# Front of a hybrid layer: modulation tables on TensorE in column groups and in two halves, late modulation rows in a ring of three buffers

### Which function is being tuned?

```python
# D_MODEL 1024, SEQ 512, CTX_LEN 256, N_MOD 6; all float32
silu_c = jax.nn.silu(c)                       # (1, 1024)
silu_cc = jax.nn.silu(c_ctx)                  # (1024,)
sh1, sc1, gt1, sh2, sc2, gt2 = split(silu_c @ ada_w + ada_b, N_MOD)      # ada_w (1024, 6 * 1024)
csh1, csc1, *_ = split(silu_cc @ ada_w + ada_b, N_MOD)
hc = modulate(rmsnorm(ctx, norm1_g), csh1, csc1)      # modulate(h, shift, scale) = h * (1 + scale) + shift
out_c, rwkv_s, mlstm_s = token_mixer(hc @ w_in, rwkv0, mlstm0, lp, False, False)
hx = modulate(rmsnorm(x, norm1_g), sh1, sc1)
out_x, _, _ = token_mixer(hx @ w_in, rwkv_s, mlstm_s, lp, True, True)
x = x + gt1 * out_x
x = x + gt2 * peer_ffn(modulate(rmsnorm(x, norm2_g), sh2, sc2), ...)
return rmsnorm(x, final_g)
```

### What was edited?

The fourth modulation tile goes to PE as well, so that no row of the first modulation is left to DVE. The weight is padded to 32 columns, and the four matmuls of k, k+1, k+2, k+3 go to four groups of 32 columns of the array; a small matrix sums the groups while the rows are turned. Tiles 0 and 2 give the channels of the first four blocks, tiles 1 and 3 those of the last four: scaling, split and the first two projection tiles run in two halves, with tiles 1 and 3 multiplied between them. The context's loads have their own semaphore, and the tokens are loaded ahead of the tables. The ring of late rows has three buffers, a tile has three rows instead of four, and the scaling of the near rows stands between the second and the third.

```diff
@@ -129,9 +129,11 @@
 PER = MOD_W // P
 LAG = 3
 LATE = (MOD_TILES - MOD_FIRST) * PER
-LATE_EACH = 4
-ORDER = (0, 2, 1)
-R_TILE = 3
+LATE_EACH = 3
+LATE_RING = 3
+ORDER = (0, 2, 1, 3)
+MOD_HALF = KT // 2
+ADA_COLS = 32
 
 
 def consts_of(b):
...
@@ -172,14 +173,15 @@
         h, xx = b.h, b.xx[:, :, 0:TX]
         xc = b.fC[:, 0:KT, :]
         ada = (b.fX[:, 0:KT, :], h[:, :, H_COL:H_COL + MOD_W])
-        silu_c = sb("silu_ctx", [P, D])[:]
-        junk = h[:, 0:D // TC, H_CTX:H_CTX + TC]
-        row = sb("mod_row", [2, len(ORDER), MOD_W])
+        silu_wide = sb("silu_wide", [P, KT, ADA_COLS])
+        group_sum = sb("mod_group_sum", [P, 2])
+        row = sb("mod_row", [P, len(ORDER), MOD_W])
         extra = sb("own_ring", [P, 2, KT, P])
         fold = sb("own_fold", [P, TO])
         flat_v = b.vM[:].rearrange("p n h v -> p (n h v)")
         sq = flat_v[:, 0:4 * (TX + TC)].rearrange("p (s n t) -> p s n t", s=2, n=2)
-        late = flat_v[:, 0:2 * D].rearrange("p (s d) -> p s d", s=2)
+        third = sb("late_row", [P, D])
+        late = [flat_v[:, 0:D], flat_v[:, D:2 * D], third[:]]
         rs2 = flat_v[:, 2 * D:2 * D + H_ALL - TC]
 
         sq2 = [ada_rows[k][:, 0:H_ALL - TC] for k in range(2)]
...
@@ -188,7 +190,7 @@
         ps_c = [psum(f"ps_pc{k}", [P, 512]) for k in range(2)]
         ps_row = [psum(f"ps_row{k}", [P, MOD_W]) for k in range(2)]
         ps_b = psum("ps_bc", [P, 2, 512])
-        ps_mod = ps_c[1]
+        ps_mod = ps_b[:, 1]
         own_rows = ada_rows[1][:, 0:len(OWN_RAW) * P]
         b.gate_parts = ada_rows[0][:, 0:TX + TC]
         parts_x, parts_c = ps_x[:, 1], ps_row[1][:, 0:TC]
...
@@ -238,17 +240,17 @@
             sp.dma_start(b.ident[:], a["ident"]).then_inc(small_in, 16)
             sp.dma_start(g1[:], a["norm1_g"]).then_inc(small_in, 16)
             sp.dma_start(bias[:], a["ada_b"]).then_inc(small_in, 16)
-            sp.dma_start(ada[0], a["ada_w"][ORDER[0]]).then_inc(ada_in[0], 16)
+            sp.dma_start(group_sum[:], a["mod_group_sum"]).then_inc(small_in, 16)
             sp.dma_start(xx, a["x_slots"]).then_inc(x_in, 16)
-            sp.dma_start(xc, a["ctxT"]).then_inc(x_in, 16)
-            sp.dma_start(ada[1], a["ada_w"][ORDER[1]]).then_inc(ada_in[1], 16)
+            sp.dma_start(xc, a["ctxT"]).then_inc(ctx_in, 16)
+            for k in range(2):
+                sp.dma_start(ada[k], a["ada_w"][ORDER[k]]).then_inc(ada_in[k], 16)
             for k in range(2):
                 sp.dma_start(ring[:, k], a["w_rw"][k]).then_inc(ring_in[k], 16)
 
-            sp.wait_ge(ada_mm, 1)
-            sp.dma_start(ada[0], a["ada_w"][ORDER[2]]).then_inc(ada_in[0], 16)
-            for r in range(PER):
-                sp.dma_start(ada_rows[r][:], a["ada_rows"][r]).then_inc(row_in[r], 16)
+            for k in range(2):
+                sp.wait_ge(ada_mm, k + 1)
+                sp.dma_start(ada[k], a["ada_w"][ORDER[2 + k]]).then_inc(ada_in[k], 16)
             sp.dma_start(h[:, :, H_NEAR:], a["x_near"]).then_inc(near_in, 16)
             for dst, src in ((cw, "conv_r"), (cs, "conv_slots"), (co, "conv_own"), (cq, "conv_q"), (edges, "near_rows")):
                 sp.dma_start(dst[:], a[src]).then_inc(conv_in, 16)
...
@@ -259,23 +261,23 @@
                 sp.wait_ge(w_lo[k], 1)
                 sp.dma_start(ring[:, k], a["w_rw"][2 + k]).then_inc(ring_in[k], 16)
 
-            sp.wait_ge(ada_mm, 2)
+            sp.wait_ge(ada_mm, len(ORDER))
             sp.dma_start(h[:, :, H_COL:H_NEAR], a["x_col"]).then_inc(near_in, 16)
 
             def late_row(n):
-                if n >= 2:
-                    sp.wait_ge(late_done, n - 1)
-                sp.dma_start(late[:, n % 2], a["ada_rows"][PER + n]).then_inc(late_in[n % 2], 16)
+                if n >= LATE_RING:
+                    sp.wait_ge(late_done, n - LATE_RING + 1)
+                sp.dma_start(late[n % LATE_RING], a["ada_rows"][n]).then_inc(late_in[n % LATE_RING], 16)
 
 
             sp.wait_ge(root_done, 3)
-            for n in range(2):
+            for n in range(LATE_RING):
                 late_row(n)
-            done = 2
+            done = LATE_RING
             for t in range(4, n_tiles):
-                ahead = [n for n in rows_of[t - 4] if n + 2 < LATE]
+                ahead = [n for n in rows_of[t - 4] if n + LATE_RING < LATE]
                 for n in ahead:
-                    late_row(n + 2)
+                    late_row(n + LATE_RING)
                     done += 1
                 if t < SPLIT_TILES + MK_TILES:
                     sp.wait_ge(w_lo[t % 2], (t - 2) // 2 + 1)
...
@@ -306,14 +308,14 @@
                     g.tensor_tensor(b.fX[:, t], b.fX[:, t], tmp[t % 2][:, n], ALU.add).then_inc(conv_done, 1)
                     g.wait_ge(conv_done, 2 * t + n + 1)
 
+            g.memset(silu_wide[:], 0.0).then_inc(padded, 1)
+            for k in range(2):
+                g.memset(tmp[k], 0.0).then_inc(blank, 1)
             for t in range(2):
                 rest(t)
 
-            g.wait_ge(small_in, 64)
+            g.wait_ge(small_in, 80)
             g.tensor_tensor(fold[:], b.ident[:, 0:TO], b.ident[:, TO:P], ALU.add).then_inc(folded, 1)
-            g.wait_ge(scaled, 1)
-            for k in range(2):
-                g.memset(tmp[k], 0.0).then_inc(blank, 1)
             for t in range(2, 4):
                 rest(t)
             for t in range(SPLIT_TILES):
...
@@ -342,25 +344,26 @@
                     act.wait_ge(w_lo[k], t // 2)
                 act.activation(wh[:, k], ring[:, k], ACT.Copy).then_inc(w_hi[k], 1)
 
-            act.wait_ge(x_in, 32)
+            act.wait_ge(x_in, 16)
             for p in range(pairs):
                 if p >= 2:
                     act.wait_ge(sum_mm, p - 1)
                 for lo, hi in halves:
+                    if p == 0 and lo:
+                        act.wait_ge(ctx_in, 16)
                     src = (xc if lo else xx)[:, 2 * p:2 * p + 2]
                     m = act.activation(sq[:, p % 2, :, lo:hi], src, ACT.Square)
                 m.then_inc(sq_done, 1)
-            copy_row(0)
             act.wait_ge(sum_mm, pairs)
 
             act.activation(rs[:, 0:TX], ps_x[:, 0], ACT.Ln, bias=b.eps[:, 0:1], scale=1.0 / D).then_inc(root_done, 1)
             act.activation(rs[:, TX:], ps_c[0][:, 0:TC], ACT.Ln, bias=b.eps[:, 0:1], scale=1.0 / D).then_inc(root_done, 1)
             act.wait_ge(root_done, 2)
             act.activation(rs[:], rs[:], ACT.Exp, scale=-0.5).then_inc(root_done, 1)
+            copy_row(0)
             copy_row(1)
             for t in range(2):
                 round_weights(t)
-            copy_row(2)
 
             def high(j):
                 act.wait_ge(scaled, 2 * j + 2)
...
@@ -376,6 +379,9 @@
                 act.activation(c, c, ACT.Identity, bias=b.mod[:, j, 1:2]).then_inc(h_done, 1)
 
             for j in range(KT):
+                if j == MOD_HALF:
+                    copy_row(2)
+                    copy_row(3)
                 high(j)
                 if j >= 2:
                     whole(j - 2)
...
@@ -444,38 +450,41 @@
         @block.tensor
         def _(pe):
             pe.wait_ge(silu_done, 1)
-            pe.wait_ge(small_in, 64)
-            for s, bank in enumerate((ps_b, ps_x)):
-                for k in range(KT):
-                    mm = pe.matmul(bank[:, k // 4, k % 4 * P:(k % 4 + 1) * P],
-                                   b.silu_c[:, k, s:s + 1].to_broadcast([P, P]), b.ident[:], start=True, stop=True)
-                mm.then_inc(bc_mm, 1)
+            pe.wait_ge(small_in, 80)
+            for k in range(KT):
+                mm = pe.matmul(ps_b[:, k // 4, k % 4 * P:(k % 4 + 1) * P],
+                               b.silu_c[:, k, 0:1].to_broadcast([P, P]), b.ident[:], start=True, stop=True)
+            mm.then_inc(bc_mm, 1)
 
             def multiply(n):
+
                 pe.wait_ge(ada_in[n % 2], (n // 2 + 1) * 16)
                 if n >= 2:
                     pe.wait_ge(row_out, n - 1)
                 for k in range(KT):
-                    mm = pe.matmul(ps_row[n % 2][0:2, :], b.silu_c[:, k, :], ada[n % 2][:, k, :],
-                                   start=(k == 0), stop=(k == KT - 1))
+                    q = k % 4 * ADA_COLS
+                    mm = pe.matmul(ps_row[n % 2][q:q + ADA_COLS, :], silu_wide[:, k, :], ada[n % 2][:, k, :],
+                                   start=(k < 4), stop=(k >= KT - 4), tile_position=(0, q))
                 mm.then_inc(ada_mm, 1)
 
-            multiply(0)
-            pe.wait_ge(bc_out, 2)
+            def turn(first):
+
+                for n in (first, first + 1):
+                    pe.wait_ge(row_out, n + 1)
+                    for q in range(PER):
+                        o = 2 * (ORDER[n] * PER + q)
+                        mm = pe.matmul(ps_mod[:, o:o + 2], row[:, n, q * P:(q + 1) * P], group_sum[:], start=True, stop=True)
+                mm.then_inc(turned_mm, 1)
+
             for p in range(pairs):
```

(118 more changed lines are left out.)

### Where does the old version spend its time?

One profiled execution on the slowest core, in us unless ns is written; L12 is line 12 of the kernel. 1 busy time (PEld: TensorE's weight loads), 2 busy tenths in 40 slices (PEclk: granted clock), 3 DMA queues, 4 the chain that ended last, 5 costly groups with the idle time before them and its releaser, 6 DMA issues. The chain is left out here.

```text
span 951.0 us, 16829 instructions; the slowest of 8 cores (934.4 to 951.0 us)
## 1 busy us (share of the span) xinstructions
PE 697.4 (73%) x6710; PEld 411.0 (43%) x6710; DVE 511.7 (54%) x1077; ACT 260.0 (27%) x598; POOL 347.4 (37%) x365
## 2 busy tenths in 40 slices
PE   5869886595999978488888888767750657666665
PEld 3248765354346425377666676653330211111111
DVE  1397668722753579566675655524348743333443
ACT  0534242111311487233333323313410210110111
POOL 0033545210020007455544533320004667676740
PEclk9879998888897997699998876958885797989898
DMA  8972665514420440400000000009608799999991
GB/s 230 336 196 77 208 203 176 199 46 151 153 61 1 146 165 26 177 2 3 2 2 2 1 2 2 1 17 328 254 13 287 231 329 309 330 318 325 327 336 45
DMA packets 38302, 143.07 MB, mean 150 GB/s; under 512 B 6424, under 2 KB 7960, under 8 KB 35296
## 3 DMA queue, kind: packets, MB, share of 16 engines
q1 hardware_dynamic: 19808, 75.11, 24.1%
q0 software_dynamic: 18432, 67.12, 21.4%
HBM read 141.95 MB, written 0.26 MB: 150 GB/s over the span
## 5 line engine op out<-in xcount | busy, mean ns | idle before, releaser
L2748 PE MATMUL ps_y<-v_rows,weighted_token_of 128*64 128x512 f32 x256 | 134.6, 662 | 101.4 <-DMA v_rows<-in_v,slot_expert 42.2
L2703 DVE SCALAR_TENSOR_TENSOR u_rows<-u_rows,h_rows 128x1024 f32<-128x1024 f32 x64 | 78.0, 1229 | 105.3 <-DMA u_rows<-in_u,slot_expert 67.6
L2748 PEld LDWEIGHTS ps_y<-v_rows,weighted_token_of 128*64 128x64 f32 x256 | 33.6, 148 | 202.0 <-issue 155.2
L2694 POOL DMA_INDIRECT u_rows<-in_u,slot_expert x64 | 73.8, 1152 | 97.7 <-DVE slot_expert L2636 68.6
L1142 POOL TENSOR_TENSOR lm<-lt,rwkv_masks 128x256 f32<-128x256 f32 x85 | 61.4, 731 | 117.7 <-PE ps_rs L1233 63.7
L2694 POOL DMA_INDIRECT v_rows<-in_v,slot_expert x64 | 66.9, 1046 | 40.6 <-PE ps_y L2748 21.5
L632 DVE SCALAR_TENSOR_TENSOR vM<-vM,silu_x 128x1024 f32<-128x1024 f32 x32 | 54.0, 1708 | 28.9 <-DMA vM<-in_ada_rows 28.8
L300 POOL TENSOR_TENSOR win_lo<-win_ring,win_hi 128x1024 fp32r<-128x1024 f32 x9 | 23.6, 2623 | 100.9 <-ACT win_hi L343 100.9
L1189 ACT ACTIVATE xd<-ps_rs 128x256 f32<-128x256 f32 x85 | 32.7, 384 | 101.2 <-PE ps_rs L1233 83.5
L1233 PE MATMUL ps_rs<-ti,lm 64*64 64x64 f32 x1088 | 48.5, 241 | 9.5 <-DVEq L1479 5.4
L1233 PE MATMUL ps_rs<-xd,td 64*64 64x64 f32 x1088 | 47.8, 234 | 9.4 <-DVE td L1480 3.4
(11 more groups left out here) (478 smaller groups left out, 1453.1 us busy)
## 6 DMA issues: line engine op xcount, KB each, us to landing
vM<-in_ada_rows SPq DMA_DIRECT2D x32, 512.0 KB, 4.1
wide<-in_w_wide SPq DMA_DIRECT2D x8, 2048.0 KB, 13.4
gate_w<-in_w_wide SPq DMA_DIRECT2D x10, 1024.0 KB, 6.7
win_ring<-in_w_rw SPq DMA_DIRECT2D x14, 512.0 KB, 5.8
fX<-in_ada_w SPq DMA_DIRECT2D x2, 2048.0 KB
x_slots<-in_x_slots SPq DMA_DIRECT2D x1, 2048.0 KB, 17.6
h_f<-in_ada_w SPq DMA_DIRECT2D x1, 2048.0 KB
ada_row<-in_ada_rows SPq DMA_DIRECT2D x4, 512.0 KB
```

The costliest lines, as they stand in the source:

```text
L2694: g.indirect_dma_start(out=rows[:, s % ring], out_offset=None, in_=table, in_offset=by).then_inc(arrived[s % ring], 16)
L2703: v.scalar_tensor_tensor(out=u[:, s % RU], in0=u[:, s % RU], scalar=1.0, in1=b.h2_rows[:], op0=ALU.mult, op1=ALU.mult, accum_out=dots[:, s ...
L2748: mm = pe.matmul(ps_y[k][0:TO, :], lhs[:, s // GROUP % 2, s % GROUP], vv[:, s % RV, k * (D // 2):(k + 1) * (D // 2)], start=(s == 0), stop ...
```

### How fast was the old version?

| | before |
|---|---|
| time, median of 3 | 949.67 us (949.2 to 950.74) |
| the profiled execution | 952.81 us; span of its slowest core 951.0 us, of the eight 934.4 to 951.0 |
| mean granted clock of PE on that core | 0.849 |
| busy share of the span | PE 73%, DVE 54%, POOL 37%, ACT 27% |
| first projection matmul | 62.0 us |
| DVE's eight passes over the rows of tile 3 | 43.6 to 57.8 us |
| DMA from 20 to 40 us | busy share 1.00, 333 GB/s |
| idle time of PE before a tile's first matmul, ended by the taps | 12.9 us in 5 times |
| last late row summed into the modulation | 230.0 us |

### What did the forecast say?

The modulation, then DVE's pitch with late rows waiting for loads, then the last scaling behind four late rows set the pace. Gains of 18, 10 and about 7 sum to 35, less 2: 917 us, range 903 to 934.

### What happened to the run time?

The kernel now needs 2.4% less time.

The changed kernel took 928.39 us (median; 927.06 at its fastest) against 950.2 us for the kernel before on the same chip: ratio 0.9764, 95% interval 0.9739 to 0.9788. That is about 22 us less; 33 were forecast, and the range of 903 to 934 us held it. The profiled execution took 929.17 us, its slowest core (core 4) 927.4 us.

The account below looks back on a forecast made before the run.

Parts of the forecast that it names:

- 18 us for an earlier start of the projections: Modulation before the first projection matmul: cheaper tables and split halves let the first two tiles end 18 us earlier.
- 10 for a shorter pitch: Projection tiles: three late rows a tile and a third buffer shorten seven tiles, together worth 10 us.
- 7 for the end of the front: Last scaling of near rows: fewer late rows stand before it and five move under later matmuls, about 7 us.
- column groups make a table cheap: Modulation on PE: four matmuls side by side, a form that took 1.92 us for 16 matmuls, instead of 7.03 a tile.
- the first two tiles would end near 62 us: First two projection tiles: they end near 62 us instead of 78 to 82, which is 18 us.
- the second half's scaling near 50 us: Scaling before the projections: loads of 12.6 MB at 333 GB/s let the second half start near 50 us.
- the earlier start adds up with the shorter pitch: Whole front: the 18 us from the start and 10 from the tiles were summed as separate gains.
- seven tiles would go from 12.7 to 11.3 us each: Projection tiles: PE needs about 10.6 us, DVE 8 to 12; seven tiles at 11.3 instead of 12.7 give 10.
- two rows fewer before the last scaling: End of the near rows' scaling: two late rows instead of four stand before the last one; with five moved rows, about 7.
- the gain in the front carries through: Behind the front: the engines wait for each other there, so the front's gain reaches the whole time.
- 2 us for a lower clock and for rows beside GpSimd: Deduction from the sum of 35: 2 us for a lower clock and rows that slow down beside GpSimd.
- a denser front: Slower case: serial column groups, second-half loads holding PE and a denser front lowering the clock give some 957 us; chance 0.03.

### Why was the prediction right in direction and range, and wrong in its parts?

The main cause: in the kernel before, DVE set the pitch of the nine projection tiles, since four late rows with their waits for two buffers stood between the taps of two tiles. The pitch was 13.4 us, PE's own need about 10.8. With three rows a tile alone, and nothing else changed, the front ended at 209.9 us instead of 226.1 (mean of the cores); with the whole change it ended at 208.4, and the kernel took 928.39 us instead of 950.2. With the modulation alone it took 946.26 us (949.13 for the kernel before beside it).

The prediction added up 18 us for an earlier start of the projections, 10 for a shorter pitch and 7 for the end of the front, less 2. That the time, 928.39 us, lay in its range of 903 to 934 is in part luck: the largest term was mostly not there, and the second was larger than forecast.

- **That column groups make a table cheap: right.** A table took 1.92 us instead of 7.03, a factor of 3.7. The Trainium skill, "TensorEngine Tiling (Array Packing)", section "Theoretical Speedup", gives a speedup of up to 4 for a small dimension of at most 32. The trace agrees, with 3.7.
- **That the first two tiles would end near 62 us instead of 78 to 82, worth 18 us: wrong, this is the step that failed.** ACT took tile 1 at 76.7 us, 5.5 us earlier, and tile 2 only 3.1 earlier. The first matmul did come 18.7 us earlier. The prediction put the second half's scaling near 50 us, by the loads alone; it began at 60. What held it was the order on PE: the last table's matmuls stand behind the first half of both tiles and ran at 56.23 us, right behind them, and DVE stood idle for 11.4 us. With both tables moved ahead of the second tile, DVE started again at 55.95 to 57.0 us, so this explains about 3.4 of the 10 us in the mean of the cores. The rest is the first half of the first tile, which PE ended only at 49.98 us, and then the tables' own way to DVE; no kernel moved the tables ahead of that. Three smaller losses: DVE's first scaling ran beside GpSimd's work on the weights (2.72 us instead of 0.75, and 2.01 instead of 0.24 for the scale itself); PE waited 3.55 us for the weights of tile 2, because the two first tiles, which used to end four us apart, now end about 1 us apart and free their weight buffers together; and behind PE's two new waits the granted clock was 0.50, from 64 to 67 and from 78 to 81 us, where a matmul of 512 columns took 0.63 us instead of 0.40.
- **That the earlier start adds up with the shorter pitch: wrong.** With the rows alone changed, and the first matmul at 61.18 us, the front ended at 208.5 us, as with the whole change (208.4). The modulation alone, with the old rows kept, brought the end of the front forward by 1.5 us and took 3 us off the whole time (ratio 0.9965). Part of the reason seems to be that with the whole change PE waited longer for the low parts of the weights (5.7 us in all, 2.8 with the rows alone) and its pitch was 10.8 us instead of 10.6; the rest was not traced.
- **That seven tiles would go from 12.7 to 11.3 us each, worth 10: right in mechanism, too small.** From tile 1's end to tile 8's end the kernel before needed 89.4 us and the changed one about 75.5, 10.8 a tile: 14 us. The prediction expected DVE to stay a limit; PE was the limit at most tiles (DVE waited for ACT's copy of PE's result ahead of seven of the nine), and DVE was held up for a late row only 1.2 us in all. These are the slowest cores; in the mean of the eight the end of tile 8 came 16.1 us earlier instead of 19.4.
- **That two rows fewer before the last scaling give 7 us: too large.** From the end of tile 8 on PE to the end of the last scaling it was 20.7 us and became 17.0. Between the last two scalings stand three late rows and not two, since tile 7's third row comes behind its scaling. About half of these 3.7 us is the last scaling itself, which took 3.72 us beside GpSimd's sums of 128x512 in the kernel before and 1.80 in the changed one, where these sums were done. Behind the last scaling 1.9 us were lost (37.7 us became 39.6; 3.0 in the mean of the cores), in the stretch into which five late rows had moved. With four rows a tile in the changed kernel, which leaves none there, the mean of that stretch went back from 38.7 to 35.4 us, so the moved rows cost about 3 us.
- **That the gain in the front carries through: right.** The end of the front on the slowest cores came 21.25 us earlier and the time fell by 21.8; in the mean of the cores it was 17.7 and 18.0.
- **2 us for a lower clock and for rows beside GpSimd: both are there, in another place than a denser front.** From 80 to 160 us the granted clock of the cores, in stretches of 40 us, was 0.94 to 1.00, not below the kernel before (0.87 to 1.00). But on the slowest core it was 0.50 from 64 to 67 and from 78 to 81 us, behind PE's two new waits. Late rows took mostly 2.2 to 2.6 us beside GpSimd instead of 1.2, but PE paced most tiles, and what this cost in all was not tried. With the tables moved ahead, four cores had 0.81 from 80 to 160 us.

The sum that came out: 5.5 for the start, 14 for the pitch, 3.7 for the tail, less 1.9 behind it, is 21.3 us, against 18, 10 and 7.

Two buffers serve as well as three at three rows a tile (927.74 us), and four rows as well as three with three buffers (profiled execution 927.3 us). So the two measures largely replace each other: either brings DVE's tile down to about what PE needs (pitch 11.1 and 11.2 us). The parting of the rows by the scaling was not tried alone; the kernel with three rows alone had no parting and came within 1.5 us of the whole change's front. Why a load takes so long that two buffers leave DVE waiting was not tried either.

### What carries over to other kernels?

Before moving work forward, ask which engine sets the pitch of the loop behind it: a start that was 18.7 us earlier was worth 3 us, while one row less of background work in each turn of the loop was worth 16 us at the end of the front. Background work is to be cut, or given buffers, until the engine that does it needs no more than the pacing engine, and no further: what is put off comes back behind the loop (five rows cost about 3 us there). Here either measure was nearly enough. When a stage is split in two halves, put the producer of the second half ahead of the consumer's bulk of the first on the in-order engine, or the halves leave a gap (11.4 us of DVE here, and 4.06 us of PE with a stretch at half clock behind it).

### What did the runs show of the hardware that was not expected?

- A DVE operation on 128x4 elements that started at 35.59 us, while a GpSimd operation on 128x1024 ran, took 1.94 us and ended at 37.53; GpSimd's ended at 37.51. Two such DVE operations without GpSimd took 0.24 us together. The scaling of 128x512 that started at 37.64 ended at 40.36, 0.55 us behind GpSimd's next one (39.81); alone it takes 0.75. So both last as if they had waited for GpSimd's running operation to end. The Trainium skill, "SBUF — State Buffer", section "Who interferes with whom", says that a DVE instruction with two SBUF inputs contends with a GpSimd instruction that reads SBUF. The trace agrees: these have two, and the operation at 35.39 us, whose inputs are one of PSUM and one of SBUF, took 0.17 us beside GpSimd and 0.18 without it.
- In one execution of the kernel with both tables moved ahead, four of the eight cores (2, 3, 6, 7) had a mean granted clock of 0.81 over 80 us, and core 3 a pitch of 12.4 us from tile 2 to 4, while the other four, with the same program, had 0.91 to 1.00; on core 0 of these the same pitch was 10.8.
- On the slowest core of the changed kernel PE waited 4.06 us until 64.09 and 3.55 us until 77.92, and the granted clock was 0.50 (1.2 GHz) from 64 to 67 and from 78 to 81 us. On three other cores the clock over the 3 us behind the second wait was 0.52 to 0.62. In the kernel before, PE waited 0.48 us until 82.67 and the clock was 1.00 (2.4 GHz) behind it.
